# Pooling products and the next block's transposes ahead of gates and values, from the second mixer block on

### What is the reference?

```
h = rmsnorm(x, norm_mix_g); u = h @ w_in                 # 1024 -> 1536 columns
y_conv = conv31(val * sigmoid(gate)); LayerNorm; silu    # 512 channels
y_pool = (trailing mean over 2/4/8/16 - self) @ pool_w * pool_scale   # 512 channels
x = x + concat(y_conv, y_pool) @ w_out
x = x + cross_attention(rmsnorm(x), rmsnorm(mem))        # 4 heads, 256 memory tokens
x = x + conv_ffn(rmsnorm(x))                             # 2816 wide, gated, width-3 conv
out = rmsnorm(x)
```

### What was edited?

From the second block on, TensorE does the four pooling products and the transposes of the next block before the gates and values of the block; ScalarE and VectorE follow with the same order (`pool_step`; `root` and the evictions ahead of `glu_out`). The squares of a block's rows move from the head of the iteration that normalizes them to the end of the one before. The two halves of `silu` go one gate earlier, each ahead of its `tanh`. The load of the key weights waits for the last value product in place of the last pooling product. The first block keeps its order. No instruction is added or taken away.

```diff
--- before.py
+++ after.py
@@ -279,6 +279,8 @@
 
             def stage1(b):
                 e.wait_ge(*te.at(("mix", b * 4 + 3)))
+                if b:
+                    pools(b)
                 h = hT[:, b % 2]
                 for c in range(4):
                     if b == 0:
@@ -287,6 +289,11 @@
                     mms(bk[:], [(w_in[:, 2 * c, k, :], h[:, k, :]) for k in range(KD)]).then_inc(*m_gate.ev((b, c)))
                     bk = bank(("val", b, c), glu, (b, c))
                     mms(bk[:], [(w_in[:, 2 * c + 1, k, :], h[:, k, :]) for k in range(KD)]).then_inc(*m_val.ev((b, c)))
+                if b == 0:
+                    pools(b)
+
+            def pools(b):
+                h = hT[:, b % 2]
                 for g in range(4):
                     if b == 0 and g % 2 == 0:
                         e.wait_ge(*d_win[4 + g // 2].at(0))
@@ -570,7 +577,7 @@
                     e.dma_start(out=xr[:, i, :], in_=mix_rows(dx, b, i)).then_inc(*d_xr[i].ev((b, i), 16))
 
             def squares(b):
-                for i in range(4):
+                for i in range(4 if b <= NB else 0):
                     t = b * 4 + i if b < NB else i
                     ph = "mix" if b < NB else "mem"
                     e.wait_ge(*d_xin[i].at((ph, t)))
@@ -588,25 +595,31 @@
             load_next(1, 3)
             e.wait_ge(*d_gain.at(0))
             e.wait_ge(*d_vec.at(0))
-            for it in range(NB):
-                if it:
-                    squares(it + 1)
-                for c in range(4):
-                    tanh(it, c)
-                    if it >= 2 and c in (1, 2):
-                        silu(it - 2, c - 1)
-                    if it == 0 and c == 2:
-                        squares(1)
+            def pool_step(it):
                 for g in range(4):
                     if it + 1 < NB:
                         normed("mix", (it + 1) * 4 + g, xin[:, g, :])
                         load_next(it + 2, g)
                     upool(it, g)
+
+            for it in range(NB):
+                if it:
+                    pool_step(it)
+                for c in range(4):
+                    if it >= 2 and c in (0, 1):
+                        silu(it - 2, c)
+                    tanh(it, c)
+                    if it == 0 and c == 2:
+                        squares(1)
+                if it == 0:
+                    pool_step(0)
                 if it >= 2:
                     load_xr(it - 2)
                 if it >= 1:
                     conv_sq(it - 1, 0)
                     conv_sq(it - 1, 1)
+                if it < NB:
+                    squares(it + 2)
                 if it >= 1:
                     pscale(it - 1)
             for i in range(4):
@@ -855,19 +868,21 @@
             e.tensor_scalar(out=gx16[:], in0=vcol(V_GX, KD), scalar1=1.0 / 16.0, scalar2=None, op0=ALU.mult).then_inc(*dgx.ev(0))
             e.wait_ge(*d_vec.at(0))
             for it in range(NB):
+                if it:
+                    root(*(("mix", (it + 1) * 4) if it + 1 < NB else ("mem", 0)), 4)
+                    if it + 1 < NB:
+                        for i in range(4):
+                            evict("mix", (it + 1) * 4 + i, hT[:, (it + 1) % 2, :, i * 128:(i + 1) * 128], V_GMIX)
                 for c in range(4):
                     glu_out(it, c)
                     if it == 0:
                         table(8 + 2 * c)
                         table(9 + 2 * c)
-                    if c == (1 if it else 2):
-                        if it + 1 < NB:
-                            root("mix", (it + 1) * 4, 4)
-                        else:
-                            root("mem", 0, 4)
-                if it + 1 < NB:
+                    if it == 0 and c == 2:
+                        root("mix", 4, 4)
+                if it == 0:
                     for i in range(4):
-                        evict("mix", (it + 1) * 4 + i, hT[:, (it + 1) % 2, :, i * 128:(i + 1) * 128], V_GMIX)
+                        evict("mix", 4 + i, hT[:, 1, :, i * 128:(i + 1) * 128], V_GMIX)
                 if it >= 1:
                     for q in range(4):
                         conv_out(it - 1, q)
@@ -1089,7 +1104,7 @@
             e.dma_start(out=w_out[:], in_=dw_out).then_inc(*d_wout.ev(0, 16))
             for it in range(NB):
                 if it == NB - 1:
-                    e.wait_ge(*m_pool.at((NB - 1, 3)))
+                    e.wait_ge(*m_val.at((NB - 1, 3)))
                     for i in range(2):
                         e.dma_start(out=wk[:, :, i * 512:(i + 1) * 512], in_=dw_k[:, :, i * 512:(i + 1) * 512]).then_inc(*d_wk[i].ev(0, 16))
                 tree(it)
```

### What did one profiled run look like?

The page is one execution under the profiler, slowest core; times in us unless marked ns, Lnnn a source line. Parts: engine busy times, 40 slices in busy tenths (PEclk is TensorE's granted clock), DMA queues, the critical chain, the costliest instruction groups (busy, mean ns, idle before and its releaser), DMA issues.

```text
span 1746.5 us, 30315 instructions; the slowest of 8 cores (1728.0 to 1746.5 us)
## 1 busy us (share of the span) xinstructions
PE 1609.3 (92%) x8528; PEld 772.1 (44%) x8528; DVE 1198.4 (69%) x2349; ACT 834.9 (48%) x1695; POOL 550.8 (32%) x804
## 2 busy tenths in 40 slices
PE   3688988997966999999999999999999999999997
PEld 1344543554522444444444444444444444444433
DVE  4465566776733677767887878787677787777764
ACT  2343454443324666664665454454444544544431
POOL 4766533556000000000343333333223333333320
PEclk9889999999988999999999999999999999999999
DMA  8558766768665699995653554554556455554412
GB/s 178 113 111 197 163 156 163 202 190 211 114 185 155 164 216 215 201 216 182 227 195 105 169 180 152 193 162 141 181 156 201 139 163 176 162 153 144 134 65 79
DMA packets 149349, 288.56 MB, mean 165 GB/s; under 512 B 79584, under 2 KB 89952, under 8 KB 148320
## 3 DMA queue, kind: packets, MB, share of 16 engines
q1 hardware_dynamic: 133440, 219.89, 41.2%
q0 software_dynamic: 5952, 31.07, 11.2%
q10 hardware_dynamic: 9792, 35.66, 7.4%
HBM read 241.86 MB, written 61.87 MB: 174 GB/s over the span
## 4 chain that ended last, share of the span: by engine, by line
PE 72%; DMA 11%; DVE 7%; issue 5%; ACT 2%; SPq 1%; ACTq 1%; DVEq 0%; POOLq 0%; POOL 0%
PE pmb L269 68%; DMA t<-x 8%; PE pmb L316 2%; DMA x<-t 2%; DVE t L826 2%; ACT t L482 1%; DMA t<-t 1%; ACTq L570 1%; SPq L1133 1%; PE ptb L388 1%; DVE t L687 1%; PE ptb L277 1%; DVE t L685 0%; DVE t L783 0%; DVE t L689 0%
## 5 line engine op out<-in xcount | busy, mean ns | idle before, releaser
L269 PE MATMUL pmb<-t,t 128*128 128x512 bf16 x6816 | 1510.0, 383 | 62.5 <-ACT t L639 15.0
L269 PEld LDWEIGHTS pmb<-t,t 128*128 128x128 bf16 x6816 | 668.1, 99 | 875.6 <-issue 105.8
L826 DVE SCALAR_TENSOR_TENSOR t<-pmb,t,t 128x511 f32<-128x511 f32 x352 | 262.0, 744 | 105.4 <-POOL t L1030 81.3
L548 ACT ACTIVATE t<-pmb,t 128x512 f32<-128x512 f32 x352 | 274.7, 785 | 76.4 <-PE pmb L269 76.0
L1038 POOL TENSOR_TENSOR t<-t 128x512 bf16<-128x512 f32 x176 | 231.4, 1315 | 201.0 <-ACT t L554 148.9
L829 DVE SCALAR_TENSOR_TENSOR t<-pmb,t,t 128x510 f32<-128x510 f32 x352 | 263.5, 749 | 36.7
L471 ACT ACTIVATE t<-t 128x1024 bf16<-128x1024 f32 x132 | 139.3, 1056 | 200.2 <-DVE t L788 160.3
L788 DVE TENSOR_TENSOR t<-pmb,t 128x512 f32<-128x512 f32 x192 | 129.1, 687 | 121.2 <-PE pmb L269 99.7
L1030 POOL TENSOR_TENSOR t<-t,t 128x2 f32<-128x2 f32 x264 | 68.4, 259 | 440.1 <-ACT t L548 381.7
L554 ACT ACTIVATE t<-t 128x512 f32<-128x512 f32 x176 | 110.6, 628 | 74.0 <-DVE t L829 73.7
L547 ACT COPY t<-pmb 128x2 f32<-128x2 f32 x264 | 41.6, 158 | 170.3 <-PE pmb L269 169.6
(11 more groups left out here) (84 smaller groups left out, 951.8 us busy)
## 6 DMA issues: line engine op xcount, KB each, us to landing
t<-wub SPq DMA_DIRECT2D x176, 512.0 KB, 3.9
t<-x SPq DMA_DIRECT2D x96, 512.0 KB, 5.4
t<-x ACTq DMA_DIRECT2D x64, 512.0 KB, 11.2
x<-t SPq DMA_DIRECT2D x64, 512.0 KB, 5.7
out<-t SPq DMA_DIRECT2D x32, 512.0 KB, 5.1
wub<-w_up POOLq DMA_DIRECT2D x22, 512.0 KB, 9.1
t<-w_down POOLq DMA_DIRECT2D x11, 512.0 KB, 8.4
t<-t SPq DMA_DIRECT2D x128, 34.0 KB, 8.1
```

What stands on the lines that cost most here:

```text
L269: ins = e.matmul(out, lhsT=l, rhs=r, start=(i == 0), stop=(i == n - 1))
L548: e.activation(out=aGV[n % NA][:, xi, :], in_=bk[:], func=AF.Identity, scale=vcol(V_FW + ch * 3 + 2), bias=vcol(V_FB + ch)).then_inc(*fa.e ...
L826: e.scalar_tensor_tensor(out=a[:, 1:512], in0=bk[:, 0:511], scalar=vcol(V_FW + ch * 3 + 1), in1=a[:, 1:512], op0=ALU.mult, op1=ALU.add).th ...
```

### How long did it take before?

| what | value |
|---|---|
| time, median of 3 (lowest to highest) | 1754.06 us (1751.17 to 1760.62) |
| the profiled execution's own time | 1748.04 us |
| its span, slowest core (all: 1728.0 to 1746.5) | 1746.5 us |
| TensorE matmul busy | 1609.3 us, 92% |
| VectorE busy | 1198.4 us, 69% |
| ScalarE busy | 834.9 us, 48% |
| GpSimd busy | 550.8 us, 32% |
| chain that ended last, by engine | TensorE 72%, DMA 11%, VectorE 7%, issue 5% |

### What happened to the run time?

New time over old: 1.059, so slower.

The changed kernel takes 1855.11 us (median of 1853.32, 1855.11 and 1862.52) against 1752.62 us for the kernel before; the ratio is 1.059, 95% interval 1.053 to 1.065. Medians in this document leave out executions in which the cores of one die ran at a lower granted clock than the others (one of 2023.99 us here). 1808 us, at most 1832, was predicted: the direction was right, and about half of the loss (47 of 102 us) was not foreseen.

The account below looks back on a forecast made before the run. In the mixer TensorE was taken to run almost without a gap, lacking only what comes from VectorE. Stalls of some 65 us, less 8 to 13 us given back, net about +54 us: 1808 us, range 1785 to 1832.

Parts of the forecast that it names:

- A wait of about 12 us before the first transpose: Mixer, TensorE after the first pooling product (285.0 us): idles about 12 us until the root behind VectorE's LayerNorm application allows transposing.
- Similar sums give 10 to 12 us each, some 65 us: Mixer, six iterations with next-block transposes behind a pooling product: each loses 10 to 12 us, some 65 us; the last none.
- the sum: One mixer iteration: stall, transpose, three pairs, gates and values put the convolution start at about 318.4 instead of 308.43, 10 us later.
- the matmuls behind the stall: Mixer, TensorE after the transposes: 64 gate and value matmuls at 0.217 us each, 13.9 us.
- The residual waits given back: Mixer: residual loads issued earlier relative to the convolution, behind less traffic, end additions' 10.6 us hold on TensorE; 8 to 13 us.
- The way in which the time would not have been slower: Mixer: root finds VectorE free before the first pooling product ends, residual waits vanish, about 1740 us; faster 0.04, within 0.5% 0.03.

### Why was the prediction right in direction and half of the size?

The main cause: the change puts the next block's transposes almost first on TensorE, while on VectorE two things that they need, the reciprocal root of the row norms and the evictions (copies of the transposed blocks out of PSUM), still follow the LayerNorm statistics and application of the iteration before, the LayerNorm tail. TensorE waits 12.2 us in each of four iterations, 10.84 and 19.90 us in two others. The stalled step in turn holds up `silu` on ScalarE and the rearranging behind it (16 transfers that lay out the output of `silu`), for which the output projection waits 34.8 us in all. The runs that show it leave out the transposing of rows behind the mixer, which alone changes little (1856.45 us against 1855.11). With the root done an iteration early such a kernel took 1817.69 us; with `silu` ahead of the stalled step, 1818.48; with the root early and `silu` between the pooling copies, 1798.33; with the transposes put back behind gates and values, 1791.93.

1. *A wait of about 12 us before the first transpose* was forecast, for a root that stands behind the LayerNorm application. It was right, mechanism and size: the trace has 12.17, 12.17, 12.18 and 12.17 us, and ScalarE is released by the root's last operation. Doing the root an iteration early cut this wait to 0.99 us.

2. *"Similar sums give 10 to 12 us each, some 65 us"* for six iterations was too low. The six waits are 19.90 + 10.84 + 48.69 = 79.4 us. The second iteration was mis-sized: VectorE is idle for 16 us ahead of its root there, which waits for rows of `x` that land at 81 to 83 us; the kernel before had hidden all but 5.35 us of that behind gates and values.

3. *The step that failed is that the sum ended at the start of the convolution.* It shifted the convolution by the stall and took what follows to move with it. But ScalarE's new order put `silu` behind the four normalizations and pooling copies. The rearranging, started 10.1 us into an iteration before, started 25.3 us into it. As TensorE was stalled too, this alone took only 3.3 of the 23.2 us between that start and the projection's. But it also met other traffic, at a DMA share of 0.75 in place of 0.39: the last transfer landed 26.2 us after the first was issued, in place of 16.4. The output projection waited 8.11, 10.99, 7.99, 6.53 and 1.15 us, 34.8 together; with the 14 us of point 2 that is about the 47 us by which the forecast fell short. Moving `silu` alone ahead removed these waits and 38.0 us; the difference may lie in the clock, next point.

4. *TensorE's clock* had no term: the matmuls behind the stall were counted at 0.217 us each. In the trace of the changed kernel the granted clock, in the column ahead of the DMA share, falls in a wait and is back later; the two levels, 0.50 and 1.00, are 1.2 and 2.4 GHz. The first row is the head of the output projection behind its wait of 10.99 us, the second a wait before a first transpose, the third a stretch without waits:

```profile
258.60:261.60 3.00, 3.00 (x8) 1.07 (x8) 0.00 (x0) 0.00 (x0) 0.00 (x0) 0.50 0.21 58
286.00:291.00 5.00, 0.12 (x2) 0.15 (x3) 2.19 (x13) 1.15 (x1) 0.00 (x0) 0.50 0.00 0
...
301.00:311.00 10.00, 10.00 (x48) 4.57 (x47) 2.40 (x5) 7.16 (x18) 9.10 (x12) 1.00 0.68 182
```
```profile
258.52 15.00 PE L269 MATMUL pmb<-t,t 128*128 128x512 bf16 x56 [10.99 <-DMA t<-t]
```

The 56 matmuls of the output projection take 12.25 us without a wait ahead of them and 15.00 us behind this one; the eight of a pooling product behind a late transpose take 2.85 to 3.62 in place of 1.89. The Trainium skill, "TensorE: Matmul & The Clock Gate", Part 1, says that the default state is throttled and activity releases the throttle; the stretches at 0.50 and 1.00 agree.

5. *The residual waits given back*, 8 to 13 us, were right: the kernel before held TensorE for 10.6 us behind the residual additions between 130 and 460 us, and the changed kernel has no such wait. The reason given, residual loads issued earlier and behind less traffic, fits: in the iteration shown they are issued 1.4 us before the convolution starts in place of 0.3 us after it, and land after 10.4 us (median) in place of 16.4. With `silu` moved ahead, where the projection does not stall, there is no such wait either; with the root early and `silu` between the pooling copies 3.2 us of it are back.

6. *The way in which the time would not have been slower*, VectorE free for the root in time, would not have been enough. With the root early and `silu` between the pooling copies the kernel is still 2.4% slower than the one before (95% interval 1.7 to 3.2%): the third transpose waits about 7.2 us in each of five iterations for an eviction behind the same tail (36 us), and the second iteration keeps 20.95 us.

The waits on TensorE's timeline from 60 us to the end of the query products add up to 141 us in the changed kernel and 51 before. This is 90 of the 97 us by which the stretch up to the value products is longer; the wait right ahead of the value products has 2.5 more (12.12 against 9.65). How much of the rest is the clock was not measured apart. The early squares and the later load of the key weights, two further parts of the change, were not tried alone.

### What carries over to other kernels?

To move an engine's work ahead, move what feeds it ahead on every engine in its chain: here each engine got the new order, but the operation that the moved work needs was already behind another stage's tail on VectorE. Count the slack of each later consumer from where its producer now stands, and the traffic that the producer now meets, not only the first stall: here 23.2 us were there for 16.4 us of issue and landing before, and 19.9 us for 26.2 after. Work that waits for nothing, such as the gates here, is best left where the tail of another engine is still running.

### What did the runs show of the hardware that was not expected?

VectorE's operations were longer where GpSimd worked beside them. In the run with the root early and `silu` between the pooling copies no wait holds up the first pooling copies, so GpSimd's window sums, which read them, fall on VectorE's LayerNorm tail; VectorE and GpSimd there, core 3:

```profile
316.86 2.03 DVE L785 TENSOR_TENSOR t<-t,t 128x1024 f32<-128x1024 f32 x1 [0.17 <-DVE t L782]
```
```profile
316.50 1.31 POOL L1015 TENSOR_TENSOR t<-t,t 128x512 bf16<-128x512 f32 x1 [0.22 <-POOLq L1011]
```

The same operation takes 1.23 us in the changed kernel, where GpSimd's sums start only at 363.69 us, behind it. In the run with the transposes put back behind gates and values the root's operations of 0.16 us took up to 1.33 us (at 331.11 us, beside GpSimd). So that run's root, 3.1 us elsewhere, lasted 6.1 (331.11 to 337.20), which is part of why it gained less than forecast. The Trainium skill, "SBUF — State Buffer", section "SBUF: two separate sides", says that a VectorE operation with two inputs in SBUF and a GpSimd operation that reads SBUF contend for one port pair, exclusively and for a whole instruction; the operation above, which loses 0.8 us beside one of 1.31 us that began 0.36 us earlier, agrees with that. No run here took GpSimd's work away to show it alone.

The issue of the same 16 transfers of 32 KB took SyncE's queue 9.81 us at a DMA share of 0.38 and 18.50 us at 0.75. No run changed the traffic alone.
